# Seven block products of sums in place of eight in the second layer's first projection

## The edit

The 4 latent tiles and 4 column blocks are taken as two problems (r = 0: column blocks 2 and 3, which are v; r = 1: blocks 1 and 0, which are u). In each, two tiles (1 and 3 for h = 0, 2 and 4 for h = 1) and the two halves of the 1024 rows make a 2 x 2 block matrix on the left, and the two halves of the rows and the two column blocks one on the right. The 2 x 2 block product is made by the form with seven products (Winograd's variant of Strassen) in place of eight: `product` is four `matmul` calls, where `project` is eight. The context tile keeps `project`. The sums of tiles (`tile_sums`, four of 128 x 1024) and of weights (four of 128 x 2048 for each r, two of them in place) are made by VectorE, and so are the sums of products out of PSUM (fourteen of 128 x 512 for each r). ScalarE copies the first product of each quarter out of PSUM and applies GELU in place in SBUF. The `ada` steps, the loads of the weight blocks, and the order of VectorE's work on v are put at other places.

```diff
@@ -72,8 +72,8 @@
 ADA_AFTER = {(0, 0, 1): (0, 4), (0, 0, 2): (0, 5), (0, 0, 3): (0, 6), (0, 0, 4): (0, 7), (0, 1, 0): (0, 8),
              (0, 1, 1): (0, 9), (0, 1, 2): (0, 10), (0, 1, 3): (0, 11), (0, 2, 1): (1, 0), (0, 2, 3): (1, 1),
-             (0, 3, "s"): (1, 2), (0, 3, "e1"): (1, 3), (1, 3, 1): (1, 4), (1, 3, 3): (1, 5), (1, 1, 0): (1, 6),
-             (1, 1, 2): (1, 7), (1, 1, 4): (1, 8), (1, 0, 1): (1, 9), (1, 0, 2): (1, 10), (1, 0, 3): (1, 11)}
+             (0, 3, "s"): (1, 2), (0, 3, "e1"): (1, 3), (1, 0, 2): (1, 4), (1, 0, 7): (1, 5), (1, 0, 3): (1, 6),
+             (1, "p", 1): (1, 7), (1, 1, 1): (1, 8), (1, 1, 2): (1, 9), (1, 1, 7): (1, 10), (1, 1, 3): (1, 11)}
 IN_BZ, SPLIT = 4, 5
 LOADS = [(("ada", 0, b), b) for b in range(4)]
...
@@ -93,7 +93,14 @@
-TILE_STEPS = [("t", 0), ("p", 0), ("t", 1), ("t", 2), ("p", 1), ("t", 3), ("p", 2), ("t", 4), ("p", 3), ("p", 4)]
+TILE_STEPS = [("t", 0), ("p", 2), ("t", 1), ("t", 2), ("p", 3), ("t", 3), ("w", 0), ("t", 4), ("w", 1)]
+PAIR_BLOCKS = [(2, 3), (1, 0)]
+PRODUCTS = [1, 2, 6, 7, 5, 3, 4]
+H_FOLDED = 1
+SUMS_FOR = {(0, 6): 2, (0, 7): 3, (0, 5): 3, (0, 3): 4, (0, 4): 5, (1, 6): 6, (1, 5): 7, (1, 4): 8}
+COND_SILU, V_GELU, U_GELU = 1, 2, 3
 class Plan:
...
@@ -215,11 +222,18 @@
         if step[0] == "t":
             for h in range(2):
                 add(("tt", step[1], h), "dve" if h else "act")
+        elif step[0] == "p":
+            add(("p", 1, step[1], 0), "act")
         else:
-            add(("p", 1, 2, step[1]), "act")
-    for blk in (3, 1, 0):
-        for t in range(TT):
-            add(("p", 1, blk, t), "act")
+            add(("w", 0, 1, step[1]), "act")
+    for r in range(2):
+        if r:
+            for blk in PAIR_BLOCKS[r]:
+                add(("p", 1, blk, 0), "act")
+        for step in PRODUCTS:
+            for h in range(2):
+                if (r, step) != (0, 1):
+                    add(("w", r, step, h), "act" if step == 1 else "dve")
     add(("ws",), "act")
     for t in range(TT):
         for b in range(2):
...
@@ -377,8 +391,14 @@
         wst = PS[:, 512:1024].rearrange("p (g n) -> p g n", g=SG)
         vgain = PS[:, 1024:2048]
         sqv = Hr[:, 0:1024]
-        ssv = Hr[:, 1024:1044]
-        msv, rsv = Hr[:, 1044:1064], Hr[:, 1064:1084]
+        ssv, msv, rsv = PS[:, 2048:2068], PS[:, 2068:2088], PS[:, 2088:2108]
+        def four(a):
+            return a.rearrange("p (c n) -> p c n", c=4)
+        tile_sums = {k: four(Hr[:, 1024 * k:1024 * k + 1024]) for k in range(1, 5)}
+        weight_sums = [{3: four(UV[:, 5120:7168]), 2: four(UV[:, 7168:9216])},
+                       {3: four(RING[:, 16384:18432]), 2: four(RING[:, 6144:8192])}]
         g_b = BZ[:, 0:2048].rearrange("p (q n) -> p q n", q=2)
         sc_b = BZ[:, 2048:4096].rearrange("p (q n) -> p q n", q=2)
...
@@ -590,6 +610,20 @@
         def blk_ap(key):
             return block(place[key][0])
+        def row_half(key, half):
+            if key == ("in", 1, 1):
+                return four((RING[:, 4096:6144], RING[:, 10240:12288])[half])
+            return blk_ap(key)[:, 4 * half:4 * half + 4, :]
+        def pair_tiles(h):
+            return 1 + h, 3 + h
+        def quarter(r, row, h, col):
+            t, b = pair_tiles(h)[row], PAIR_BLOCKS[r][col]
+            return (V1, U1)[r][:, t, 512 * (b % 2):512 * (b % 2) + 512]
         ada_v = ada_w.rearrange("l (p b i) (g n) -> l g b p i n", b=4, i=2, n=4 * 512)
...
@@ -817,20 +851,23 @@
                         for b in (2, 3):
                             load_block(("in", 1, b), sgin_v[b])
                     sp.wait_ge(got[TT - 1], 32)
-                    load_block(("in", 1, 0), sgin_v[0])
                     sp.wait_ge(carry_mm, TT + 1)
                     load_ada(1, 4)
-                    wait_job(sp, ("p", 1, 2, TT - 1))
-                    load_block(("in", 1, 1), sgin_v[1])
-                    load_block(("out", 1, 0), sgout_v[0])
-                    for b in (5, 6):
+                    load_block(("in", 1, 0), sgin_v[0])
+                    for half in range(2):
+                        sp.dma_start(row_half(("in", 1, 1), half), sgin_v[1][:, 4 * half:4 * half + 4, :])\
+                            .then_inc(block_in[1], 16)
+                    for b in range(5, 8):
                         sp.wait_ge(ada_mm, ADA_N + b)
                         load_ada(1, b)
-                    wait_job(sp, ("p", 1, 3, TT - 1))
+                    wait_job(sp, ("w", 0, 4, 1))
                     load_block(("out", 1, 1), sgout_v[1])
-                    for b in range(7, 12):
+                    for b in range(8, 12):
                         sp.wait_ge(ada_mm, ADA_N + b)
                         load_ada(1, b)
+                    wait_job(sp, ("w", 1, 2, 1))
+                    sp.wait_ge(folded, SUMS_FOR[1, 4])
+                    load_block(("out", 1, 0), sgout_v[0])
             for t in range(TT):
                 sp.wait_ge(x_out, TT + t + 1)
                 sp.dma_start(ydst(t), X[:, t, :]).then_inc(out_done, 16)
...
@@ -1186,12 +1223,22 @@
                 act.wait_ge(rstd, 2 * TT + t + 1)
                 nc.scalar.activation(H[:, t, :], X[:, t, :], ACT.Copy, scale=rs[:, t:t + 1]).then_inc(normed, 1)
-            def gelu(b, t):
-                key = ("p", 1, b, t)
-                dst = V1 if b >= 2 else U1
+            def context_gelu(b):
+                key, dst = ("p", 1, b, 0), V1 if b >= 2 else U1
                 wait_job(act, key)
-                nc.scalar.activation(dst[:, t, 512 * (b % 2):512 * (b % 2) + 512], jbank(key)[:, :],
+                nc.scalar.activation(dst[:, 0, 512 * (b % 2):512 * (b % 2) + 512], jbank(key)[:, :],
                                      ACT.Gelu_apprx_tanh).then_inc(job_read_act, 1)
+            def first_products(r, h):
+                copy_job(("w", r, 1, h), quarter(r, 1, h, 0))
+            def quarter_gelus(r):
+                for step, row, col in ((2, 0, 0), (5, 1, 1), (3, 0, 1), (4, 1, 0)):
+                    for h in range(2):
+                        wait_read(act, ("w", r, step, h))
+                        a = quarter(r, row, h, col)
+                        ins = nc.scalar.activation(a, a, ACT.Gelu_apprx_tanh)
+                ins.then_inc(nonlinear_done, 1)
             norm_squares(0)
             norm_rows(0)
...
@@ -1201,26 +1248,28 @@
             norm_rows(1)
             norm_squares(3)
             norm_rows(2)
-            gelu(2, 0)
+            context_gelu(2)
             read_tile(1, ("tt", 1, 0), 1)
             read_tile(1, ("tt", 2, 0), 2)
             norm_squares(4)
             norm_rows(3)
-            gelu(2, 1)
+            context_gelu(3)
             norm_rows(4)
             read_tile(1, ("tt", 3, 0), 3)
-            gelu(2, 2)
+            first_products(0, 0)
             read_tile(1, ("tt", 4, 0), 4)
-            gelu(2, 3)
-            gelu(2, 4)
+            first_products(0, 1)
             act.wait_ge(sumsq, 3 * TT)
             act.dma_start(ws, sg_w_s[0].rearrange("g p q -> p g q")).then_inc(act_in, 16)
             act.dma_start(vgain, sg_v_gain[0:1, :].to_broadcast([P, D])).then_inc(act_in, 16)
             with nc.allow_non_contiguous_dma(reason="512 scalars, one per partition and group"):
                 act.dma_start(bs, sg_b_s[0].rearrange("g p -> p g")).then_inc(act_in, 16)
-            for b in (3, 1, 0):
-                for t in range(TT):
-                    gelu(b, t)
+            quarter_gelus(0)
+            for b in PAIR_BLOCKS[1]:
+                context_gelu(b)
+            for h in range(2):
+                first_products(1, h)
+            quarter_gelus(1)
             copy_job(("ws",), wst, jbank(("ws",))[:, :].rearrange("p (g n) -> p g n", g=SG))
             for t in range(TT):
                 for h in range(2):
...
@@ -1770,32 +1819,106 @@
                 if t == 2:
                     read_tile(1, ("tt", 0, 1), 0)
                 add_last(0, t)
-            for t in range(1, TT):
-                read_tile(1, ("tt", t, 1), t)
-                if t == 1:
-                    mean_square(2 * TT + TT - 1)
+            above, below = HT[:, :, P:3 * P], HT[:, :, 3 * P:TOK]
+            def weights_32(r):
+                one, two = [("in", 1, b) for b in PAIR_BLOCKS[r]]
+                wait_block(dve, one)
+                wait_block(dve, two)
+                tt(weight_sums[r][3], row_half(two, 1), row_half(two, 0), ALU.subtract)
+                if r:
+                    wait_job(dve, ("w", 0, 4, 1))
+                return nc.vector.tensor_tensor(weight_sums[r][2], weight_sums[r][3], row_half(one, 0), ALU.add)
+            def weights_1(r):
+                one, two = [("in", 1, b) for b in PAIR_BLOCKS[r]]
+                wait_job(dve, ("p", 1, PAIR_BLOCKS[r][1], 0))
+                return nc.vector.tensor_tensor(row_half(two, 0), row_half(two, 0), row_half(one, 0), ALU.subtract)
+            def weights_4(r):
```

(129 more changed lines are left out.)

## The computation

```python
def spatial_gating(z, v_gain, w_s, b_s):
    z = jax.nn.gelu(z)
    u, v = jnp.split(z, 2, axis=-1)
    v = rmsnorm(v.reshape(B, L, SG_GROUPS, SG_GROUP_DIM), v_gain.reshape(SG_GROUPS, SG_GROUP_DIM))
    vc = v.reshape(B, L // CHUNK, CHUNK, SG_GROUPS, SG_GROUP_DIM)
    s = jnp.einsum('gpq,bnqgd->bnpgd', w_s, vc) + b_s.T[:, :, None]
    return u * s.reshape(B, L, SG_WIDTH)
...
        sh1, sc1, g1, sh2, sc2, g2 = ada_chunks(cond, ada_w[layer], ada_b[layer])
        h = modulate(x, norm1_g[layer], sh1, sc1)
...
            mix = spatial_gating(h @ sg_w_in[j], sg_v_gain[j], sg_w_s[j], sg_b_s[j]) @ sg_w_out[j]
        x = x + g1 * mix
        h = modulate(x, norm2_g[layer], sh2, sc2)
        x = x + g2 * moe(h, router_w, router_b, moe_w_gate[layer], moe_w_up[layer], moe_w_down[layer])
```

## Baseline

| | |
|---|---|
| time, median of 3 runs | 1017.33 us (1016.71 to 1024.7) |
| the profiled execution's own time | 1017.21 us |
| its span | 1014.5 us |
| TensorE (PE) busy | 941.9 us (93%) |
| VectorE (DVE) busy | 423.8 us (42%) |
| ScalarE (ACT) busy | 181.2 us (18%) |
| GpSimd (POOL) busy | 153.3 us (15%) |
| chain that ended last, share on PE | 82% |
| both layers' `project` matmuls (L1864), 560 records | 252.1 us |

### One profiled run, no edit

The page is one execution under the profiler, slowest core; times in us unless marked ns, Lnnn a source line. Parts: engine busy times, 40 slices in busy tenths (PEclk is TensorE's granted clock), DMA queues, the critical chain, the costliest instruction groups (busy, mean ns, idle before and its releaser), DMA issues.

```text
span 1014.5 us, 11402 instructions
## 1 busy us (share of the span) xinstructions
PE 941.9 (93%) x4332; PEld 446.2 (44%) x4332; DVE 423.8 (42%) x948; ACT 181.2 (18%) x387; POOL 153.3 (15%) x153
## 2 busy tenths in 40 slices
PE   2799998988799989999997899999999999999997
PEld 0433343665545545443442444333554544434432
DVE  0211148147636677433335512510226677423337
ACT  4111100056601101111111520000111111111100
POOL 4000065017700001100004200100000001000003
PEclk9899999989999999999999899999999989999999
DMA  8968743646151067999987507624171056999978
GB/s 342 407 236 332 300 151 109 215 140 171 42 220 42 22 274 264 388 421 416 420 335 284 184 27 253 249 84 170 79 260 41 22 225 262 370 422 423 421 289 304
DMA packets 67964, 243.94 MB, mean 240 GB/s; under 512 B 7376, under 2 KB 22512, under 8 KB 49472
## 3 DMA queue, kind: packets, MB, share of 16 engines
q1 hardware_dynamic: 42032, 201.20, 50.3%
q0 software_dynamic: 8528, 27.99, 7.4%
q10 hardware_dynamic: 17344, 13.96, 4.5%
HBM read 215.01 MB, written 27.33 MB: 239 GB/s over the span
## 4 chain that ended last, share of the span: by engine, by line
PE 82%; DMA 5%; DVE 5%; issue 3%; ACT 2%; POOL 2%; SPq 1%; POOLq 0%; DVEq 0%; ACTq 0%
PE bank L1864 23%; PE bank L2012 14%; PE bank L1876 14%; PE bank L2026 8%; PE bank L1835 4%; PE bank L1821 3%; DMA ring<-in_ada_w 3%; PE bank L2003 2%; PE bank L1915 2%; DMA bz<-in_ada_w 1%; DVE bz L1307 1%; PE bank L2293 1%; DMA y_rows<-uv 1%; POOL h_feat L950 1%; PE bank L2349 1%
## 5 line engine op out<-in xcount | busy, mean ns | idle before, releaser
L1864 PE MATMUL bank<-ring,h_feat 128*128 128x512 f32 x560 | 252.1, 607 | 8.0 <-ACT h_feat L981 3.1
L1864 PEld LDWEIGHTS bank<-ring,h_feat 128*128 128x128 f32 x560 | 106.6, 194 | 149.6 <-issue 141.8
L1876 PE MATMUL bank<-ring,h_feat 128*128 128x512 f32 x320 | 145.3, 599 | 0.0
L2012 PE MATMUL bank<-ring,uv 128*32 128x512 f32 (+2 forms) x592 | 142.0, 594 | 2.2 <-ACT uv L1029 2.0
L1876 PEld LDWEIGHTS bank<-ring,h_feat 128*128 128x128 f32 x320 | 58.0, 190 | 59.9 <-issue 59.7
L2012 PEld LDWEIGHTS bank<-ring,uv 128*32 128x32 f32 (+2 forms) x592 | 46.2, 128 | 68.6 <-issue 65.0
L2026 PE MATMUL bank<-ring,uv 128*32 128x512 f32 (+2 forms) x296 | 72.7, 596 | 1.2 <-issue 0.6
L1553 DVE TENSOR_TENSOR uv<-uv,bank 128x256 f32<-128x256 f32 x25 | 10.5, 420 | 127.2 <-ACT uv L1037 127.2
L899 POOL TENSOR_SCALAR h_tok<-h_tok 128x384 f32<-128x384 f32 (+1 forms) x40 | 44.1, 1115 | 67.5 <-DVE h_tok L1726 67.4
L923 POOL DMA_INDIRECT uv<-h_rows,small x23 | 21.8, 947 | 192.6 <-PE bank L2003 157.8
L2012 PE MATMUL bank<-bz,uv 128*64 128x512 f32 (+1 forms) x112 | 49.4, 594 | 0.0
(11 more groups left out here) (282 smaller groups left out, 1149.5 us busy)
## 6 DMA issues: line engine op xcount, KB each, us to landing
bz<-in_ada_w SPq DMA_DIRECT2D x12, 2048.0 KB, 7.3
ring<-in_moe_w_gate SPq DMA_DIRECT2D x20, 1024.0 KB, 12.5
ring<-in_moe_w_up SPq DMA_DIRECT2D x20, 1024.0 KB, 14.7
ring<-in_moe_w_down SPq DMA_DIRECT2D x20, 1024.0 KB, 15.3
ring<-in_ada_w SPq DMA_DIRECT2D x8, 2048.0 KB, 15.1
h_tok<-in_moe_w_down SPq DMA_DIRECT2D x12, 1024.0 KB, 15.9
y_rows<-uv SPq DMA_DIRECT2D x23, 512.0 KB, 15.1
ring<-in_na_w_in SPq DMA_DIRECT2D x4, 2048.0 KB, 14.9
```

Source lines behind the costliest of these rows:

```text
L1864: last = mm(jbank(key)[:, :], HT[:, cc, P * t:P * (t + 1)], w[:, cc, :], start=cc == 0, stop=cc == DC - 1)
L1876: last = mm(jbank(key)[:, :], HT[:, cc, P * t:P * (t + 1)], blk_ap(("out", layer, b))[:, cc, :], start=cc == 0, stop=cc == DC - 1)
L2012: last = mm(bank[2][32 * q:32 * (q + n), :], XT[:, b, cc, 32 * q:32 * (q + n)], w[:, :, cc, :], start=cc == 0, stop=cc == DC - 1)
```

## Timing with the edit

Run time went down by 1.5%.

The changed kernel takes 1002.6 us (median; 1001.05 to 1004.24), the kernel before, with one run more, 1017.95 us. The ratio is 0.9845, 95% interval 0.9825 to 0.9866: 15.4 us less by the medians, 13.6 to 17.8 us by the interval. The profiled execution took 1002.31 us, with a span of 1000.5 us.

The account below looks back on a forecast made before the run. TensorE was taken to bound the kernel, busy 132.51 of 133 us from 592 to 725 us. Terms -14.0 + 0.7 + 0.5 = -12.8 us took 1017.3 to 1004.5 us, 8 times in 10 between 1002 and 1009.

Parts of the forecast that it names:

- sixteen matmul calls: Second layer's first projection: 160 calls become 144; sixteen calls, thirty-two records, take 14.00 us, so minus 14.0 us.
- That this becomes time: 592 to 725 us: time taken from TensorE's row is taken from the end, if new sums keep ahead.
- VectorE's new work: Projection stretch: weight, tile and product sums add 44 us beside 26.90 us of old VectorE work; no stall counted.
- A sum of 128x2048: Weight sums on VectorE: each estimated at 2.45 us, twice a sum of 128x1024.
- The narrow place: Second half: VectorE's first product sum about 39 us after it begins; TensorE wants the freed bank at about 44 us.
- the step that the first half has slack: First half of the latent projection: slack everywhere; the second half is tighter.
- the strongest way to a slower kernel: Second half: VectorE's queue some 20 us behind, full banks stop TensorE, about 1023 us; slower by over 1% given 0.05.
- copy of the gating weights at the end: End of projection: last product passes VectorE (0.69), GELU (0.60), then the copy, formerly only GELU and copy: plus 0.7 us.
- waits for modulation blocks and semaphores: Changed projection: small new waits for semaphores and modulation blocks, plus 0.5 us.

## Looking back

### Why the prediction of 1004.5 us held, and which of its terms did not

**The main cause is the sixteen matmul calls that the seven-product form leaves out, and it was sized rightly.** The second layer's first projection needs 160 calls with plain blocks and 144 with seven products for eight on the latent tiles. Thirty-two records, two of a call, take 14.00 us in the traces before and after; TensorE's busy time in the stretch fell by 13.9 us (163.17 to 149.25). With sixteen calls put back into the changed kernel, and all else of the change kept, the time returned to 0.9986 (0.997 to 1.0002) of the kernel before, where the change as it is had 0.9845 (0.9825 to 0.9866).

**That this becomes time was read rightly too.** In 592 to 725 us of the trace before TensorE was busy 132.51 of 133 us. An engine that fills its stretch gives back what is taken from it one to one, if nothing new holds it up. The wait list of the changed stretch shows no wait of TensorE for VectorE.

**VectorE's new work is hidden, as forecast.** It was put at 44 us; VectorE's busy time in the stretch grew by 40.9 us. A sum of 128x2048 was estimated at 2.45 us, twice the 1.23 us of 128x1024, and took 2.28 to 2.29 us. Two sums of 128x1024 (1.22 us each in the trace after) would be 2.44 us, so by these numbers about 0.16 us of a sum does not grow with its length, and the estimate counted that part twice. The Trainium skill's page "VectorE: DVE Perf Modes" (section "The TRN2 errata") has a float32 tensor_tensor add at (N + 151)/0.96 ns, with 2.29 us at 2048 elements and 0.69 us at 512. The trace agrees, with 2.28 to 2.29 us at 2048 and, with one operand in PSUM, 0.689 us at 512.

**The narrow place was named where it is.** The prediction had VectorE's first product sum of the second half (the column blocks of u) about 39 us after that half begins, and the bank that this sum frees wanted by TensorE at about 44 us. In the trace after, that half begins at 636.1 us, and the sum is the first of these three:

```profile
674.72 1.88 DVE L1853 TENSOR_TENSOR uv<-bank,uv 128x512 f32<-128x512 f32 x3
```

It starts at 674.7 us and ends at 675.4 us; the second tile pair's seventh product, which takes over the bank, starts at 680.5 us (the last eight of the thirty-two records from 670.04 us). That is 38.6 us and 44.4 us, and a slack of 5.1 us. With 12.6 us of needless VectorE work ahead of that sum TensorE stood 7.52 us, which is 12.6 less 5.1, and the time was 1013.7 us; with the same work in the first half it did not stand at all, and the time was 1003.7 us. That extra work in the first half cost nothing also bears out the step that the first half has slack. So the strongest way to a slower kernel that the prediction named (VectorE's queue late in the second half, so that full banks stop TensorE) exists, but begins only behind 5 us more work there.

**What missed: a term left out and two small ones too large.** The prediction's terms come to 12.8 us less. The stretch from the context tile's first projection to the first gating product shows:

| term | forecast | traces |
|---|---|---|
| sixteen calls | -14.0 | -13.9 |
| wait for ScalarE's reading of tile 1 | not in the sum | -1.1 |
| copy of the gating weights at the end | +0.7 | +0.4 |
| waits for modulation blocks and semaphores | +0.5 | -0.1 |
| together | -12.8 | -14.7 |

All three misses lie on the same side, so none made up for another: the measured 1002.6 us is 1.9 us under the forecast and 0.6 us above the lower end of its range (1002 us), which reached further to the slow side.

The omitted term stood in the trace before, as 1.1 us in which TensorE waited for ScalarE ahead of the second projection; the change puts the context tile there, whose transposes were read long before. With that reordering alone made in the kernel before, the wait vanished from the trace and 0.3 us came back as waits for modulation blocks; the time itself (ratio 0.9982, 0.996 to 1.0004) does not prove it. The copy at the end cost less because it did not start straight behind the GELU before: it waited 0.28 us for its own transposes, and that part of the delay was free.

**What stays open.** The medians fell by 15.4 us and the stretch by 14.7 us. Some 0.9 us of the fall lie outside the profiled span: the time exceeded the span by 1.75 to 1.85 us in each of 23 executions with the change, those with sixteen calls put back among them, and by 2.40 to 3.02 us in each of the 31 without it whose span is on record, those with the reordering alone among them. The forecast had no term for this, and no run shows which part of the change brings it. The interval of the ratio is 4 us wide, and the parts of the trace ahead of the stretch and behind it differ by 3 us from run to run where TensorE's work is the same, so the rest is not explained further.

### What to carry to other kernels

Where one engine fills its stretch to the last percent, count the instructions that leave it and multiply: that is the gain, if the work that moves to other engines has its results ready before the first engine wants the buffers. Look for the one point where the other engine's queue stands closest to that (here 5.1 us), since the same 12.6 us of extra work cost nothing in one half and 10 us in the other. And read each wait in the list before the change against the new order: a job put in another place can also remove a wait.

### What was not expected of the hardware

A stall of TensorE cost more than its length. When it had stood 7.52 us, the granted clock was 0.50 (1.2 GHz) in the next 2.3 us and eight matmul records took 5.75 us in place of 3.50 us. The Trainium skill's page "TensorE: Matmul & The Clock Gate" (Part 1, What's actually happening) says that the clock is gated by how busy the engine has been and lists 1.2 and 2.4 GHz as its two states; the trace agrees, with 0.50 behind the stall and 1.00 ahead of it.

Float32 matmuls did not slow down beside VectorE: thirty-two records took 14.00 us beside ten VectorE products in a row on SBUF (VectorE busy 13.6 of 13.9 us), and 14.00 us in the changed kernel without them (VectorE busy 4.4 of 13.9 us).
